# Which slots VectorE sums itself: every third one everywhere, or every second one outside the attention loop

## The edit

`on_dve(n)` says whether slot n is VectorE's. GpSimd, TensorE, ScalarE and VectorE all use it, through the running counts `pe_slots` and `dve_slots` too. Before, in both front stages, these were the slots with k divisible by 3 below 88 (`ACT_FROM`): 30 in each. After, they are the even ones below 88 except those from the plan's `stick` up to `o`: from 34 up to 66 in the first front stage and from 30 up to 66 in the second. That makes 28 and 26. From 88 on the diagonals are ScalarE's as before. Nothing else is changed.

```diff
         def on_dve(n):
 
-            return 16 + SLOTS <= n < 16 + 3 * SLOTS and (n - 16) % SLOTS < ACT_FROM and (n - 16) % SLOTS % 3 == 0
+            if not 16 + SLOTS <= n < 16 + 3 * SLOTS:
+                return False
+            k, plan = (n - 16) % SLOTS, PLAN_DVE[(n - 16) // SLOTS - 1]
+            return k < ACT_FROM and not plan["stick"] <= k < plan["o"] and k % 2 == 0
```

## The computation

```python
# first block: layer 0 pools, layer 1 attends; each is followed by peer()
q = einsum(hx, w_query)                       # 8 heads, 2 halves of 128
s = einsum(q, sub_keys); top_s, top_i = top_k(s, 16)
best_s, best_pos = top_k(sums of pairs of top_s, 16)
gate = softmax(best_s)
u_sel, v_sel = take(u, expert), take(v, expert)          # rows of 1024 floats
act = gelu(einsum('btd,bthkd->bthk', hx, u_sel))
y = einsum('bthk,bthkd->btd', gate * act, v_sel)

# stick-breaking attention of layer 1, 16 heads of 64
z = q_blk @ kp * scale
log_keep = where(valid, log_sigmoid(-z), 0)
after = reverse cumsum(log_keep) - log_keep
wgt = where(valid, exp(log_sigmoid(z) + after), 0)
out = wgt @ vp
```

## Where the time went without the edit

| | |
|---|---|
| time, median of 3 | 2144.41 us (2142.0 to 2145.87) |
| profiled execution | 2142.77 us, span 2140.8 us |
| TensorE busy | 1813.2 us (85%) |
| VectorE busy | 1387.9 us (65%) |
| ScalarE busy | 715.2 us (33%) |
| GpSimd busy | 1041.0 us (49%) |
| mean DMA rate over the span | 331 GB/s |
| gathered by indirect DMA | 553.72 MB of 708.03 MB |
| granted TensorE clock, mean | 0.957 |

### Its profile

One profiled execution on the slowest core, in us unless ns is written; L12 is line 12 of the kernel. 1 busy time (PEld: TensorE's weight loads), 2 busy tenths in 40 slices (PEclk: granted clock), 3 DMA queues, 4 the chain that ended last, 5 costly groups with the idle time before them and its releaser, 6 DMA issues.

```text
span 2140.8 us, 22387 instructions
## 1 busy us (share of the span) xinstructions
PE 1813.2 (85%) x7101; PEld 1070.2 (50%) x7101; DVE 1387.9 (65%) x3072; ACT 715.2 (33%) x1647; POOL 1041.0 (49%) x1067
## 2 busy tenths in 40 slices
PE   8799777778978787797888876987777998989998
PEld 6555222212734452265545523532222986778996
DVE  2567888656379459856885795455555655567874
ACT  2344443430244113313431332011001445545653
POOL 0476777774557547765675676667774000000000
PEclk7999999998989989998999999999999999999999
DMA  4799999998989999999899999999998453345564
GB/s 180 272 408 408 409 409 409 409 407 332 387 338 380 410 409 409 393 408 402 319 371 409 409 408 393 409 410 406 409 410 338 148 167 117 121 146 155 186 188 132
DMA packets 195139, 708.03 MB, mean 331 GB/s; under 512 B 21816, under 2 KB 23104, under 8 KB 194768
## 3 DMA queue, kind: packets, MB, share of 16 engines
q0 software_dynamic: 152064, 553.72, 65.9%
q1 hardware_dynamic: 41248, 150.65, 20.2%
q10 hardware_dynamic: 1712, 2.24, 0.3%
HBM read 704.81 MB, written 1.06 MB: 330 GB/s over the span
## 4 chain that ended last, share of the span: by engine, by line
PE 43%; DMA 30%; POOL 9%; DVE 7%; issue 7%; ACT 4%; ACTq 0%; DVEq 0%; SPq 0%; POOLq 0%
DMA a<-in_peer_u,eidx 22%; PE ps L878 17%; PE ps L604 11%; DMA a<-in_peer_v,eidx 7%; POOL a L427 4%; POOL a L417 4%; PE ps L491 3%; PE ps L627 2%; DVE a L1792 2%; PE ps L724 1%; PE ps L786 1%; PE ps L825 1%; PE ps L809 1%; DVE ring_r L1965 1%; PE ps L827 1%
## 5 line engine op out<-in xcount | busy, mean ns | idle before, releaser
L604 PE MATMUL ps<-a,diag 128*128 128x512 f32 (+1 forms) x1872 | 922.6, 626 | 227.7 <-DMA a<-in_peer_v,eidx 121.7
L1792 DVE SCALAR_TENSOR_TENSOR a<-a,ps 128x1024 f32<-128x1024 f32 x512 | 622.6, 1218 | 341.4 <-DMA a<-in_peer_u,eidx 323.9
L604 PEld LDWEIGHTS ps<-a,diag 128*128 128x128 f32 (+1 forms) x1872 | 333.8, 192 | 755.2 <-issue 496.2
L417 POOL DMA_INDIRECT a<-in_peer_u,eidx x528 | 523.3, 991 | 383.8 <-DVE a L1792 220.7
L427 POOL DMA_INDIRECT a<-in_peer_v,eidx x528 | 516.3, 978 | 215.6 <-issue 134.1
L1170 ACT ACTIVATE gel<-dots 128x1 f32<-128x1 f32 x528 | 104.1, 202 | 873.1 <-DVE a L1792 869.7
L878 PE MATMUL ps<-a_r 128*128 128x256 f32 (+1 forms) x1648 | 389.4, 329 | 5.9 <-DVE a_r L2193 2.4
L878 PEld LDWEIGHTS ps<-a_r 128*128 128x128 f32 x1648 | 275.4, 189 | 38.3 <-DVE a_r L2193 2.8
L1965 DVE TENSOR_TENSOR ring_r<-wring,a_r 128x1024 fp32r<-128x1024 f32 x142 | 173.3, 1223 | 135.2 <-ACT a_r L1408 135.0
L1408 ACT ACTIVATE a_r<-wring 128x1024 fp32r<-128x1024 f32 x142 | 149.4, 1053 | 76.8 <-PE ps L878 76.7
L878 PE MATMUL ps<-a_r,ring_r 128*128 128x256 f32 x512 | 142.4, 278 | 0.0
(11 more groups left out here) (284 smaller groups left out, 1589.5 us busy)
## 6 DMA issues: line engine op xcount, KB each, us to landing
wring<-in_units SPq DMA_DIRECT2D x268, 512.0 KB, 4.1
a<-in_peer_u,eidx POOLq DMA_INDIRECT x528, 13.2
a<-in_peer_v,eidx POOLq DMA_INDIRECT x528, 13.2
cs2c<-in_cs SPq DMA_DIRECT2D x1, 1792.0 KB, 13.0
a<-in_poolm SPq DMA_DIRECT2D x1, 1632.0 KB, 8.5
h<-in_xin SPq DMA_DIRECT2D x2, 512.0 KB, 4.3
bcF<-in_bc_rows SPq DMA_DIRECT2D x2, 512.0 KB, 13.3
cs2c<-in_units SPq DMA_DIRECT2D x2, 512.0 KB, 14.0
```

The costliest lines, as they stand in the source:

```text
L417: g.indirect_dma_start(ug[:, n % NU, :], None, peer_u, bass.IndirectOffsetOnAxis(ap=eidx[:, t, k:k + 1], axis=0))\
L604: last = nc.tensor.matmul(ps[0:P, 6 + j, :], diag[:, pe_slots[n] % 4, 0:P], vg[:, k % NV, j * 512:(j + 1) * 512], start=False, stop=n == 1 ...
L1792: v.scalar_tensor_tensor(ug[:, n % NU, :], ug[:, n % NU, :], 1.0, hnm if t == 2 else ps2(4), ALU.mult, ALU.mult, accum_out=dots[:, k % 8:k ...
```

## Measured

Run time stayed within half a per cent, up by 0.49%.

The changed kernel takes 2153.55 us (median; 2150.61 to 2159.13) against 2143.92 us before: ratio 1.0049, 95% interval 1.0037 to 1.0061, so 9.6 us slower.

The account below looks back on a forecast made before the run. The prediction took TensorE's slots between logits and suffix sums to bound the loops, the gathers most of the rest. Loop losses of 12 to 15 and 5 to 8 us, less 4 to 6 outside, gave 2158 us (2136 to 2180).

Parts of the forecast that it names:

- VectorE looks like the limit but TensorE is: Attention loops: VectorE is 34.8 to 37.9 us busy of 40, but its subtraction waited 17.6 us for TensorE's suffix sums.
- Second loop, plus 12 to 15 us: Second attention loop: one and a half more TensorE slots a head add 21 us over eight heads; a returning clock leaves 12 to 15.
- First loop, plus 5 to 8 us: First attention loop: 1.25 slots a head move, up to 18 us; VectorE binds more there, so 5 to 8 us net.
- Outside the loops, minus 4 to 6 us: Where gathers ran at 348 GB/s: about six fewer TensorE slots, up to 10 us, 4 to 6 us counted as gain.
- The sum: Whole kernel: both loops' losses less the gain outside them, plus 11 to 19 us, about 2158 us.
- The strongest way to the other side: Attention loops: VectorE, not TensorE, sets the pace; its 21 us come back in part, with relief outside, giving 2128 us.

## Review

### Why the prediction was right in direction and size, and where it missed

The prediction was 2158 us (2136 to 2180), slower with a chance of 0.68. The change measures 2153.55 us against 2143.92 us, ratio 1.0049 (1.0037 to 1.0061).

**Main cause.** Inside the attention loops TensorE's sums of the slots stand in its program order between the logits of one head and the suffix sums of another, and VectorE's subtraction, the exponential and the next values wait for those suffix sums. Taking VectorE's 22 slots there away gave them to TensorE, on that path. The second loop went from 115.9 to 130.4 us, VectorE's wait for the suffix sums from 17.6 to 38.4 us. With TensorE's work for just those slots taken out of the changed kernel, and all its waits kept, the second loop took 117.2 us and the kernel 2136.1 us. With about the same TensorE work, on zeros, added to the kernel before, the second loop took 135.3 us and the kernel 2163.39 us. So TensorE's time for the moved slots is the cause, and the hand-over of diagonals and gathered rows costs the second loop little, 1.3 us at these numbers.

**"VectorE looks like the limit but TensorE is": right.** The Trainium skill, page "Perfetto Trace Analysis", section "Identifying the Most-Contended Engine", says to find the most-contended engine by occupancy, and to judge TensorE by its MFU (the share of its peak arithmetic rate) and the busy share of its weight loads, not by matmul busy time. In the second loop VectorE was busy 99.9 us of 120, the weight loads 59.4 us (the rows hold no MFU). Matmul busy time, 98.2 us, could not tell the two engines apart either. What told them apart was the waits, as that page's section "Optimization Strategy" has it (find the gaps of a regime and what ends them): seven of eight subtractions waited for TensorE's suffix sums, and those waited 3.4 us for VectorE. With VectorE's own multiply-adds in the loops narrowed to 16 of 1024 columns the second loop stayed at 115.7 us, so the trace agrees with the second section, while VectorE's occupancy, the highest of these shares, pointed to the wrong engine here.

**Second loop, plus 12 to 15 us: right in size (14.5 us), its reason only in part.** The step took 21 us of added matmuls and expected a clock that comes back as TensorE idles less. Over the whole loop the granted clock rose only from 0.88 to 0.91. TensorE's 112.3 busy us there would be about 116 us at 0.88, so the clock gave back some 4 us by this estimate, which takes all of that time to go with the clock, and not the 6 to 9 us counted. Against the 21 us, zeros worth 23 us of TensorE's busy time lengthened the loop by 19.4 us while VectorE kept its slots: some of the added time fell into gaps. How the rest divides between VectorE's relief, such gaps and scatter between profiles (lengths of loops with the same slots differ by up to 2 us) stays open.

**First loop, plus 5 to 8 us: the loop's own length was about right, its place in the sum was the step that failed.** It went from 85.2 to 93.5 us. But these microseconds never reached the end. With VectorE's slots taken away inside the loops alone, and left as before outside them, the first loop took 91.4 us and ended 6.6 us later than before, at 697.4 us. VectorE's addition behind the output projection still started at 717.3 us against 716.9 us: in the kernel before that stage was waiting for gathered rows anyway, with transfers of v rows 51.8% of its chain, and none of the longer kernel's. The second loop even started 1.7 us earlier than before. In the changed kernel that stage didn't take up everything: the addition started 5.1 us later than with VectorE's slots changed outside the loops alone (709.6 against 704.5 us), and yet the second loop started at the same time (996.0 and 996.3 us). What the traces show for both is that the longer first loop held back no gathers. From 600 to 720 us the transfers ran at 365 GB/s before and at 371 GB/s with the longer loops, and 220 gathers of v rows had been issued by 720 us in both. The longer second loop did: 364 GB/s fell to 330 GB/s from 1000 to 1160 us, and 350 gathers had been issued by 1160 us instead of 354. A slot gathers 1.05 MB, which at the 409 GB/s behind the loop is 2.6 us, so four slots are some 10 us by this estimate; the profiled executions differ by 11.9 us (spans of 2140.8 and 2152.7 us), the medians by 14.7 us. That the gathers are what decides is read from the traces and not tested by a run.

**Outside the loops, minus 4 to 6 us: right, at the low end.** With VectorE's slots changed outside the loops alone the kernel took 2139.87 us, 4.0 us less. Ahead of the first loop TensorE has five slots less (the prediction counted about six), 9 us at 1.8 us each, and that loop starts 8.7 us earlier, the second only 2.7 us. Between them (720 to 960 us) the transfers ran at 404 GB/s, as they had at 405 GB/s before, so the transfers there had no room to go faster: by 996 us VectorE had done 286 dot products where it had done 285. That the gathers' rate is why most of the head start is lost is a reading of these numbers; no run tests it.

**The sum.** Plus 11 to 19 us became plus 9.6 us. Without the first loop's 5 to 8 us the same terms give 6 to 11 us.

**The strongest way to the other side** was 2128 us, if VectorE set the loops' pace. With VectorE's 22 multiply-adds in the loops made nearly free and TensorE's work left alone, the kernel took 2139.44 us, 4.4 us less than before: that is all that their time was worth.

### What to carry to other kernels

When background work is divided between engines beside a dependent chain, ask for each engine what stands behind the work in its program order, not how busy the engine is. A slot cost 1.3 us on VectorE and 1.8 us on TensorE here, and in the second loop VectorE's could be made nearly free without a gain, while zeros worth 23 us on TensorE showed for 19.4 us. Before adding the costs of two stages, look at what the next stage waits for and whether the longer stage holds the gathers back. Where the next stretch runs at the gathers' full rate, a delay that held none back was gone there (the first loop), and one that held four slots back stayed (the second).

### What the runs showed of the hardware

- A matmul of 128x512 fp32 shows as two records, each with a weight load. Cut to 16 columns, four of them took 0.62 us where a full slot took 1.8 us (7.13 us for four in a row, at a granted clock of 1.00 in both cases): a thirty-second of the columns still costs a third of the time. The Trainium skill, page "TensorE: Matmul & The Clock Gate", section "LDWEIGHTS (loading the stationary operand)", counts a weight load by the columns of the weights alone, which makes 128 / 1.2 = 107 ns an estimate for these. The four loads behind each other took 0.52 us, 130 ns each, which agrees within a quarter. Loads of the same size between full slots' matmuls took 190 ns at the same clock, 1.8 times the estimate, and there the measurement decides.
- The granted clock did not follow TensorE's busy time in one way. In the first loop it went from 0.89 (68.2 us busy of 86) to 0.94 (79.7 of 94) with the change, in the second from 0.88 (94.7 us of 116) to 0.91 (112.3 of 130). With the moved slots' matmuls cut to 16 columns, TensorE was busy 105.5 us of 124 in the second loop, and the clock was 0.83.
